# Memory keys of two attentions turned in blocks on VectorE and moved by transfers, and a residual moved ahead of a split

## The chip, the cores and the metric

The kernel runs on one core of one Trainium2 chip. Five engines of that core work from queues of their own and meet only through semaphores: TensorE (PE in the profile; its loads of the stationary operand are PEld), VectorE (DVE), ScalarE (ACT), GpSimd (POOL) and SyncE (SP), which here only issues transfers. The metric is the device time of one execution in microseconds (us).

## The reference

The program is an encoder of two layers on 256 tokens of width 1024, in float32. What matters here, for layer `i`:

```python
h = swiglu_half_step(h, ffn1_norm[i], ffn1_w_gate_up[i], ffn1_w_down[i])
z = rms_norm(h, mix_norm[i]) @ w_in[i]
z_mix, z_mem = z[..., :768], z[..., 768:]
y_mix = multiscale_pool_mixer(z_mix, ...) if i < 1 else banded_sink_attention(q, k_shared, v_shared, ...)
y_mem = memory_attention(z_mem as 4 heads of 64, mem, mem_norm[i], w_mem_kv[i], mem_q_norm[i], mem_k_norm[i])
h = h + concat([y_mix, y_mem]) @ w_out[i]
h = swiglu_half_step(h, ffn2_norm[i], ffn2_w_gate_up[i], ffn2_w_down[i])

def memory_attention(q, mem, ...):
    kv = rms_norm(mem, mem_norm_g) @ w_mem_kv       # 256 rows of memory, 4 key and 4 value heads
    q, k = rms_norm(q, q_norm_g), rms_norm(k, k_norm_g)
    logits = einsum('bshd,bmhd->bhsm', q, k) * 64 ** -0.5
    return einsum('bhsm,bmhd->bshd', softmax(logits), v)
```

Each layer thus has a memory attention, whose keys are normed per head and must stand with the head dimension on the partitions (128x512 in all) before TensorE can take the scores.

## The kernel before

Each float32 matrix product is taken as three products of rounded parts: the weights are split into a high part (a cast on ScalarE, L742) and a low part (a subtraction on VectorE, L1160), the activations likewise, and TensorE takes high x high, high x low and low x high. A 1024x512 piece of a weight matrix is two units of 512 rows, and a unit is two halves. Three buffers hold units: SP loads a half when VectorE has finished the low part of what stood there before; ScalarE, VectorE and TensorE follow through semaphores per buffer (`raw_landed`, `hi_ready`, `lo_ready`, `weights_used`). The order of the work on each engine is written out by hand, one long function per engine; an engine stands still at the first instruction whose semaphore is not there.

The stages in order are `ffn0`, `mkv0` (memory keys and values), `z0b`, `z0a` (the two column halves of `z`), the pooling, `out0`, `ffn1`, `kv` (the shared keys and values), `ffn2`, `z1a`, `mkv1`, `z1b`, the attentions, `out1`, `ffn3`. A projection runs its first 128 tokens (tile 0) over eight chunks `k` of 128 rows, three products each, then tile 1. Chunks 0 to 3 take the first unit of the weights, 4 to 7 the second; in tile 0 the product function waits at each even chunk for the low part of that half. Small work is put between chunks by a hook, a function called with `k`.

The memory keys, layer 0: VectorE copies them out of PSUM (`kv_copy`), sums their squares (`head_sums("mk0")`), GpSimd takes the roots (`head_roots`), VectorE scales (`head_scale`). TensorE then turns them by four 128x128 transposes (`turn_heads(1)`, L2044, at chunk 6 of `z0a`'s tile 0), ScalarE copies them to `mkT` with the gain (`head_copy(1)`, L925), and at chunk 0 of tile 1 TensorE takes the scores of both token tiles (`scores(0)`, `scores(1)`, L2067). VectorE takes the maxima (L1500, L1509; they need the root of the query norms `mq0`), ScalarE the exponentials, VectorE scales the probabilities (`probs_scale`, L1518 to L1527), and TensorE turns them (`turn_probs`, L2098). Between the roots of `mk0` and of `mq0` GpSimd casts three pieces of the pooling band (L707, L708).

Layer 1 is the same with `turn_heads(2)` at chunk 4 of `z1b`'s tile 1, right behind `turn_probs(3)`. Rounds 2 and 3 there are the first eight heads of the banded attention, rounds 4 and 6 its rest, 5 and 7 the memory's. VectorE's order around it is: `kv_copy` of `mkv1`'s tile 1, the split of `z1b`'s second unit, `probs_scale(2)`, `head_sums("mk1")`, `probs_scale(3)`, half a split of `out1`, `head_scale("mk1")`, the rotation of queries.

The shared keys of `kv` are already turned in another way (L1687, L720): VectorE's `transpose` turns each 32x32 block in place, and GpSimd issues 64 transfers inside the on-chip memory that carry the blocks to their partitions. Their buffers are the halves of `ycat`, `key_blocks` and `key_rows`.

At the end of the second attention (`attention_split_out`) VectorE adds the four banks of `out1` to `h` (`residual`), scales and splits them for `ffn3`, tile by tile, while TensorE turns `h` between the last chunks.

Of the kernel before, what the change touches and what calls it, by code (L numbers as in the profile page):

```python
# [11 lines left out]
ACT = mybir.ActivationFunctionType  # L12
AX = mybir.AxisListType

P = 128
D = 1024
S = 256
NT = S // P
# [4 lines left out]
HD = 64  # L23
# [4 lines left out]
MEMH = 4  # L28
# [98 lines left out]

HEADNORMS = ["mk0", "mq0", "k1", "mk1", "qa1", "qm1"]
HEADSUMS = ["mk0", "mq0", "k1", ("qa1", 0), ("qa1", 1), "mk1", ("qm1", 0), ("qm1", 1)]
HEADREADY = ["mk0", "k1", "mk1"]  # L130

HEADTS = [("mq0", 7, 1), ("mk0", 6, 0), ("mk1", 1, 3)]

QUERIES = [(0, 0), (0, 1), (1, 0), (1, 1)]
QUERY_BANK = (6, 7, 1, 3)
# [16 lines left out]
BLOCK = 32  # L152
# [44 lines left out]
def encoder_kernel(nc, a, out):  # L197

    with ExitStack() as ctx:
        def sb(name, shape, dt=F32):  # L200
            return ctx.enter_context(nc.sbuf_tensor(name, shape, dt))

        def sem(name):
            return ctx.enter_context(nc.semaphore(name))
# [11 lines left out]
        mem_blocks = z[:, :, :].rearrange("p t d -> p (t d)").rearrange("p (k t) -> p k t", t=S)  # L216
        key_blocks = ycat[:, 0, 0:NT * KVH * HD].rearrange("p (t c) -> p t c", t=NT)
        key_rows = ycat[:, 1, :].rearrange("p (n t) -> p n t", n=KVH)
        both = sb("mainT", [P, KC, 2, S], F32R)
        tr_hi = {n: sb(f"{n}T_hi", [P, KC, S], F32R) for n in ("side", "y")}  # L220
        tr_lo = {n: sb(f"{n}T_lo", [P, KC, S], F32R) for n in ("side", "y")}
# [63 lines left out]
        mem_blocks_landed = sem("mem_blocks_landed")  # L285
        mem_blocks_turned = sem("mem_blocks_turned")
        keys_landed = sem("keys_landed")
        consts_landed = sem("consts_landed")
        ident_landed = sem("ident_landed")
        gains_landed = [sem(f"gains_landed{g}") for g in range(2)]  # L290
# [229 lines left out]
        def _(sp):  # L520
# [47 lines left out]
            def load_first(k):  # L568
                sp.dma_start(w_raw[FIRST_UNIT[k // 4][0]][:, k % 4, :].rearrange("p (j f) -> p j f", j=2),
                             w_gu["ffn0"][:, k, :, 0:FB]).then_inc(first_landed[k], 16)  # L570
# [13 lines left out]
            load_first(3)  # L584
            for k in range(4, KC):
                load_first(k)
            for name, n in STAGES:
                if n == 0:
                    load_gate_up(name, 1, (1, 0) if name == "ffn0" else (0, 1))
                    if name == "ffn0":  # L590
                        sp.dma_start(ycat[:, :, :], a["mem"][0].rearrange("(t p) d -> p t d", p=P)).then_inc(mem_landed, 16)
                    load_down(name, 0)
                    with sp.Fori(2, STEPS) as i:
                        load_gate_up(name, i)
                        load_down(name, i - 1)
                    load_down(name, STEPS - 1, UNIT[name, "end"])
                    if FOLLOWING[name] is not None:
                        first_two(FOLLOWING[name])
                else:
                    for m in range(2, n):  # L600
                        load_dense(name, m)
                    first_two(FOLLOWING[name])
# [14 lines left out]
        def _(pool):  # L617
# [16 lines left out]
            def head_roots(entry):  # L634
                name, t = (entry, None) if isinstance(entry, str) else entry
                x = HEADNORMS.index(name)
                cols = slice(0, 8) if t is None else slice(8 * t, 8 * t + 8)
                pool.wait_ge(head_summed, head_no(entry))

                share, eps = (1.0, EPS * HD) if "q" in name else (1.0 / HD, EPS)  # L640
                link(nc.gpsimd.tensor_scalar(head_ms[:, x, cols], head_ss[:, x, cols], share, eps, ALU.mult, ALU.add))
                nc.gpsimd.tensor_tensor(head_rs[:, x, cols], head_ms[:, x, cols], minus_half[:, 0:8],
                                        ALU.pow).then_inc(head_scaled, 1)

            nc.gpsimd.memset(warm[:, :], 0.0).then_inc(warm_ready, 1)
            link(nc.gpsimd.memset(minus_half[:, :], -0.5))
# [55 lines left out]
            row_roots("M")  # L702
            row_roots("H2")
            head_roots("mk0")
            pool.wait_ge(consts_landed, 16 * SMALL_LOADS)
            for i in range(2):
                nc.gpsimd.tensor_copy(band0_r[i], band0[:, 2 * i:2 * i + 2, :]).then_inc(band_ready, 1)  # L707
# [15 lines left out]
            head_roots(("qa1", 0))  # L723
            head_roots(("qa1", 1))
            head_roots("mk1")
            head_roots(("qm1", 0))
            head_roots(("qm1", 1))
            row_roots("H8")
# [3 lines left out]
        def _(act):  # L732
# [184 lines left out]
            def head_copy(y):  # L917

                name, bank, g = HEADTS[y]
                if y == 0:  # L920
                    act.wait_ge(consts_landed, 16 * SMALL_LOADS)
                    act.wait_ge(ones_ready, 5)
                act.wait_ge(head_turned, y + 1)
                src, dst = ps[:, bank, :], mqT if name == "mq0" else mkT
                nc.scalar.activation(dst[:, :, :].rearrange("p n t -> p (n t)"), src, ACT.Copy,  # L925
                                     scale=head_gain_col[:, g:g + 1]).then_inc(headT_ready, 1)

            def key_copy():

                act.wait_ge(keys_landed, 16 * KVH * BLOCKS * BLOCKS)  # L930
                nc.scalar.activation(kT[:, :, :], key_rows, ACT.Copy, scale=head_gain_col[:, 2:3]).then_inc(headT_ready, 1)
# [127 lines left out]
            z_copy(0, 1, 1)  # L1059
            high_unit("out0", 0)  # L1060
            head_copy(0)
            head_copy(1)
            z_copy(0, 0, 0)
            table_of(ACT.Exp)
            exponentials(0)
# [51 lines left out]
            z_copy(1, 1, 0)  # L1117
            query_squares(1, 0)
            turned_copy(2)
            head_copy(2)  # L1120
            high_unit("out1", 1, (0,))
            query_copy(1, 0)
            z_copy(1, 1, 1)
            split("Y1", 0, 0)
            query_squares(1, 1)
            split("Y1", 1, 0)
# [18 lines left out]
        def _(dve):  # L1145
# [33 lines left out]
            def low_unit(name, m, halves=(0, 1)):  # L1179
                low(name, UNIT[name, m], unit_part(name, m)[1], halves)  # L1180
# [37 lines left out]
            def scaled_split(name, t, b):  # L1218
                scale(name, t, b)
                split(name, t, b)  # L1220
# [192 lines left out]
            def head_scale(name):  # L1413
# [4 lines left out]
                dve.wait_ge(head_scaled, head_no(name))  # L1418
                return nc.vector.tensor_tensor(v, v, rs.unsqueeze(3).to_broadcast([P, NT, nh, HD]), ALU.mult)

            def turn_pairs(v, first, tiles, tmp):

                nt, nh = v.shape[1], v.shape[2]
                x1, x2 = v[:, :, :, 0:RH], v[:, :, :, RH:ROT]
                x1_cos, x2_sin, x2_cos, x1_sin = (rope[:, first + i, tiles, :].unsqueeze(2).to_broadcast([P, nt, nh, RH])
                                                  for i in range(4))
                part = [tmp[:, i, 0:nt * nh * RH].rearrange("p (t n d) -> p t n d", t=nt, n=nh) for i in range(4)]
                nc.vector.tensor_tensor(part[0], x1, x1_cos, ALU.mult)
                nc.vector.tensor_tensor(part[1], x2, x2_sin, ALU.mult)
                nc.vector.tensor_tensor(part[2], x2, x2_cos, ALU.mult)  # L1430
                link(nc.vector.tensor_tensor(part[3], x1, x1_sin, ALU.mult))
                link(nc.vector.tensor_tensor(x1, part[0], part[1], ALU.subtract))
                return nc.vector.tensor_tensor(x2, part[2], part[3], ALU.add)
# [126 lines left out]
            def attention_split_out(name, after):  # L1560
                r = SUM_STAGES.index("out1")
                residual(r, None, 0, 0)
                low_unit(name, 0, (0,))
                split("Y1", 1, 1)
                low_unit(name, 0, (1,))
                residual(r, None, 0, 1)
                scaled_split(after, 0, 0)
                residual(r, None, 1, 0)
                scaled_split(after, 1, 0)
                scale(after, 0, 1)  # L1570
                residual(r, None, 1, 1)
                low_unit(name, 1, (0,))
                split(after, 0, 1)
                scaled_split(after, 1, 1)
                low_unit(name, 1, (1,))
# [62 lines left out]
            dve.wait_ge(mkv_ready, NT)  # L1638
            head_sums("mk0")
            low_unit("z0a", 0)  # L1640
            head_scale("mk0").then_inc(head_ready, 1)
            low_unit("z0a", 1)
            dve.wait_ge(z_ready, NT)
            head_sums("mq0")
# [54 lines left out]
            maxima(2)  # L1699
            maxima(3)  # L1700
            kv_copy(*mkv1, 1)
            low_unit("z1b", 1)
            probs_scale(2)
            dve.wait_ge(mkv_ready, 2 * NT)
            head_sums("mk1")
            probs_scale(3)
            low_unit("out1", 0, (0,))
            head_scale("mk1").then_inc(head_ready, 1)
            query_turn(1, 0)
            turned_copy(3)  # L1710
            query_sums(1, 0)
# [25 lines left out]
        def _(pe):  # L1737
# [519 lines left out]
            def memory_heads(k):  # L2257
                if k == 3:
                    pe.wait_ge(mkv_ready, NT)
                    turn_heads(0)  # L2260
                elif k == 6:
                    turn_heads(1)

            def memory_scores(k):
                if k == 0:
# [46 lines left out]
            def second_turns(k):  # L2312
                if k == 0:
                    turn_probs(2)
                elif k == 4:
                    turn_probs(3)
                    turn_heads(2)
                elif k == 6:
                    pe.wait_ge(headT_ready, 4)
                    turn_query(1, 0)  # L2320

            z1a, z1b = ("z1a", "main", "H7"), ("z1b", "main", "H7")
# [9 lines left out]
            turned_values(3)  # L2332
            pe.wait_ge(qT_ready, 3)
            scores(4)
            scores(5)

            def part_01(k):
# [56 lines left out]
```

## Time and profile before

| | |
|---|---|
| median of 3 runs | 906.36 us (906.3 to 906.68) |
| the profiled execution | 906.74 us, span 904.9 us |
| busy: PE, DVE, ACT, POOL | 899.8, 643.2, 503.2, 110.4 us (99, 71, 56, 12%) |
| granted clock of TensorE | full speed in nearly the whole span (1.0) |
| layer 0's memory attention | about 205 to 235 us of the span |
| layer 1's attentions | about 650 to 719 us |

In a row of a timeline the first number is the start in us from the span's beginning, the second how long it took, then engine, line, operation, output and input by the program's names, and shapes; `[0.76 <-ACT w_hi L742]` is idle time of that engine just before, and what ended it. Rows of one kind are merged (`x2`): the time is then from the first start to the last end. A matmul's end is modelled and overlaps the next one's start, so on PE the distance between starts is the cost. SPq is the queue in which SP issues transfers.

### The profile page before, as it was taken

What the parts mean: (1) busy time and instruction counts of PE and PEld (TensorE: products, weight loads), DVE (VectorE), ACT (ScalarE), POOL (GpSimd) and SP (SyncE); (2) the same over time, 40 slices, a digit from 0 to 9 for tenths busy, and PEclk for the clock granted to TensorE, in tenths of its full rate; (3) what the DMA queues carried; (4) which work ended last, traced back from release to release, by engine and by line L of the source; (5) the groups of instructions that cost most, each with busy time, mean ns of one, the idle gap of its engine ahead of it and who ended that gap; (6) DMA issues with size and microseconds to landing.
All of it is one profiled execution on the core that took longest, in us unless ns stands there. A gap on an engine that the chain in (4) does not pass through costs nothing.

```text
span 904.9 us, 14951 instructions
## 1 busy us (share of the span) xinstructions
PE 899.8 (99%) x4925; PEld 765.4 (85%) x4925; DVE 643.2 (71%) x1006; ACT 503.2 (56%) x753; POOL 110.4 (12%) x190
## 2 busy tenths in 40 slices
PE   9999999999999999999999999999999999999998
PEld 6888888888888888888888888888887888888887
DVE  6876567687678766566788766666888786666665
ACT  7654455565655554454564545446687764544542
POOL 2053300103000000000001930000132000000000
PEclk9999999999999999999999999999999999999999
DMA  9797665656346656565465865765443376566551
GB/s 306 257 290 225 198 193 178 188 157 215 94 139 207 212 167 204 185 190 191 130 212 162 261 202 167 217 193 171 157 141 118 93 237 220 171 212 193 169 168 46
DMA packets 140260, 168.26 MB, mean 186 GB/s; under 512 B 12520, under 2 KB 104688, under 8 KB 140224
## 3 DMA queue, kind: packets, MB, share of 16 engines
q1 hardware_dynamic: 135600, 164.67, 57.8%
q0 software_dynamic: 4448, 3.07, 1.4%
q8 instruction: 19, 0.31, 0.1%
q14 instruction: 17, 0.14, 0.1%
q10 hardware_dynamic: 176, 0.07, 0.0%
HBM read 166.19 MB, written 1.05 MB: 185 GB/s over the span
## 4 chain that ended last, share of the span: by engine, by line
PE 98%; DVE 1%; ACT 0%; issue 0%; POOL 0%; POOLq 0%
PE ps L1767 35%; PE ps L1772 18%; PE ps L1976 8%; PE ps L1974 8%; PE ps L1972 8%; PE ps L1849 5%; PE ps L1851 5%; PE ps L1850 5%; PE ps L1742 1%; PE ps L2098 1%; PE ps L1806 1%; PE ps L2182 0%; PE ps L2240 0%; PE ps L1820 0%; PE ps L2067 0%; DVE mainT L1198 0%
## 5 line engine op out<-in xcount | busy, mean ns | idle before, releaser
L1767 PE MATMUL ps<-mainT,w_hi 128*128 128x512 f32 x1376 | 467.8, 393 | 0.0
L1160 DVE TENSOR_TENSOR w_lo<-w_raw,w_hi 128x1024 fp32r<-128x1024 f32 x296 | 350.4, 1220 | 41.2 <-ACT w_hi L742 40.7
L1772 PE MATMUL ps<-mainT,w_lo 128*128 128x256 f32 x1376 | 350.4, 280 | 0.0
L742 ACT CAST w_hi<-w_raw 128x1024 fp32r<-128x1024 f32 x296 | 299.7, 1048 | 28.7 <-PE ps L1767 10.9
L1767 PEld LDWEIGHTS ps<-mainT,w_hi 128*128 128x128 f32 x1376 | 249.2, 187 | 45.8 <-DVE gate_up_f L1264 0.2
L1772 PEld LDWEIGHTS ps<-mainT,w_lo 128*128 128x128 f32 x1376 | 255.9, 189 | 13.8
L813 ACT COPY gate_up_f<-ps 128x512 f32<-128x512 f32 x88 | 51.1, 581 | 109.6 <-PE ps L1767 103.8
L1976 PE MATMUL ps<-w_hi,actT_lo 128*128 128x512 f32 x320 | 98.9, 390 | 0.0
L1974 PE MATMUL ps<-w_lo,actT_hi 128*128 128x512 f32 x320 | 98.9, 390 | 0.0
L1972 PE MATMUL ps<-w_hi,actT_hi 128*128 128x512 f32 x320 | 98.6, 389 | 0.0
L1262 DVE TENSOR_TENSOR gate_up_f<-ps,gate_up_f 128x256 f32<-128x256 f32 x88 | 37.2, 423 | 85.8 <-ACT gate_up_f L813 85.6
L819 ACT ACTIVATE gate_up_f<-gate_up_f 128x256 f32<-128x256 f32 x88 | 36.7, 418 | 106.3 <-DVE gate_up_f L1271 106.3
L1285 DVE TENSOR_TENSOR actT_lo<-gate_up_f,actT_hi 128x512 fp32r<-128x512 f32 x40 | 27.7, 691 | 64.3 <-ACT actT_hi L826 64.3
L1976 PEld LDWEIGHTS ps<-w_hi,actT_lo 128*128 128x128 f32 x320 | 60.1, 188 | 12.9
L1974 PEld LDWEIGHTS ps<-w_lo,actT_hi 128*128 128x128 f32 x320 | 60.1, 188 | 12.6
L1972 PEld LDWEIGHTS ps<-w_hi,actT_hi 128*128 128x128 f32 x320 | 60.0, 188 | 11.5
L826 ACT CAST actT_hi<-gate_up_f 128x512 fp32r<-128x512 f32 x40 | 24.8, 620 | 75.5 <-PE ps L1976 70.2
L630 POOL TENSOR_SCALAR row_ms<-row_ss 128x1 f32<-128x1 f32 x14 | 4.1, 293 | 418.4 <-ACT probs L783 418.3
L1279 DVE SCALAR_TENSOR_TENSOR gate_up_f<-gate_up_f 128x256 f32<-128x256 f32 x88 | 37.0, 421 | 22.9 <-ACT gate_up_f L819 22.9
L1271 DVE TENSOR_TENSOR gate_up_f<-gate_up_f,pT 128x256 f32<-128x256 f32 x88 | 36.4, 414 | 0.0
L1264 DVE TENSOR_TENSOR gate_up_f<-ps,gate_up_f 128x256 f32<-128x256 f32 x88 | 36.4, 413 | 0.0
L720 POOL DMA_DIRECT2D ycat<-ycat x64 | 33.8, 537 | 3.0 <-DVE ycat L1687 2.9
(243 smaller groups left out, 845.0 us busy)
## 6 DMA issues: line engine op xcount, KB each, us to landing
w_raw<-in_ffn_w_gate_up_dram SPq DMA_DIRECT2D x352, 256.0 KB, 4.0
w_raw<-in_ffn_w_down_dram SPq DMA_DIRECT2D x176, 256.0 KB, 3.5
w_raw<-in_w_in_dram SPq DMA_DIRECT2D x32, 256.0 KB, 3.5
w_raw<-in_w_out_dram SPq DMA_DIRECT2D x32, 256.0 KB, 3.4
w_raw<-in_w_mem_kv_dram SPq DMA_DIRECT2D x16, 256.0 KB, 3.3
w_raw<-in_w_kv_dram SPq DMA_DIRECT2D x8, 256.0 KB, 3.5
ycat<-in_mem_dram SPq DMA_DIRECT2D x1, 1024.0 KB, 8.7
z<-in_mem_dram POOLq DMA_DIRECT2D x32, 32.0 KB, 3.8
```

Of the source, the lines that this page charges most:

```text
L742: ins = nc.scalar.copy(half(w_hi[s], b), half(w_raw[s], b))
L813: nc.scalar.copy(gate_up_f[:, :, fb, :], ps[:, GU_BANK + 2 * fb:GU_BANK + 2 * fb + 2, S:2 * S]).then_inc(parts_copied, 1)
L1160: ins = nc.vector.tensor_tensor(half(w_lo[s], b), half(w_raw[s], b), half(w_hi[s], b).bitcast(F32), ALU.subtract)
L1262: nc.vector.tensor_tensor(silu_g[:, fb, :], ps[:, bank, 0:S], silu_g[:, fb, :], ALU.add).then_inc(gate_summed, 1)
L1767: return pe.matmul(gate_sums(fb, j)[:, :, tokens], w_hi[units[k // 4][0]][:, k % 4, cols], both[:, k, :, tokens], start=start, stop=stop)
L1772: return pe.matmul(gate_sums(fb, j)[:, 0, tokens], w_lo[units[k // 4][0]][:, k % 4, cols], both[:, k, 0, tokens], start=False, stop=False)
L1849: pe.matmul(dst, x_hi, wh, start=start, stop=False)
L1850: pe.matmul(dst, x_hi, wl, start=False, stop=False)
L1851: return pe.matmul(dst, x_lo, wh, start=False, stop=stop)
L1972: pe.matmul(dst[n], xh, wh[n], start=first and fc == 0, stop=False)
L1974: pe.matmul(dst[n], xh, wl[n], start=False, stop=False)
L1976: mm = pe.matmul(dst[n], xl, wh[n], start=False, stop=closes and (t, n) == (1, 1))
```

## The change

Both memory attentions take the way of the shared keys. `memory_key_blocks` on VectorE scales the keys and turns them in 32x32 blocks into the first half of `ycat`; SP and GpSimd each wait for that and issue eight transfers of 16 KB to the second half (SP at the start of its part for `out0` and `out1`, ahead of the rest of these weights; GpSimd behind the roots of `mk0` and `mk1`); ScalarE waits for all sixteen and copies with the gain to `mkT`. `turn_heads` and `head_copy` remain for the queries of layer 0 alone. In layer 1 VectorE's order changes: `head_sums("mk1")` goes ahead of the second unit of `z1b`, whose halves are then split with `probs_scale(2)` between them; `turn_probs(3)` goes from chunk 4 to chunk 5; ScalarE's copy of the keys goes behind `z_copy(1, 1, 1)`. At the end of the second attention, `residual(1, 0)` goes ahead of `split(0, 0)`.

```diff
-HEADTS = [("mq0", 7, 1), ("mk0", 6, 0), ("mk1", 1, 3)]
+HEADTS = [("mq0", 7, 1)]
+        memory_blocks = ycat[:, 0, 0:NT * MEMH * HD].rearrange("p (n c) -> p n c", c=P)
+        memory_rows = ycat[:, 1, 0:NT * MEMH * HD].rearrange("p (n c) -> p n c", c=P)
 # SP
+            def memory_keys(l):
+                sp.wait_ge(memory_keys_turned, l + 1)
+                for i in range(BLOCKS):
+                    for j in range(BLOCKS // 2):
+                        sp.dma_start(memory_rows[j * BLOCK:(j + 1) * BLOCK, :, i * BLOCK:(i + 1) * BLOCK],
+                                     memory_blocks[i * BLOCK:(i + 1) * BLOCK, :, j * BLOCK:(j + 1) * BLOCK]).then_inc(
+                            memory_keys_landed[l][0], 16)
             for name, n in STAGES:
+                if name.startswith("out"):
+                    memory_keys(int(name[3]))
 # GpSimd: memory_keys is the same for j in range(BLOCKS // 2, BLOCKS), on pool
             head_roots("mk0")
+            memory_keys(0)
             pool.wait_ge(consts_landed, 16 * SMALL_LOADS)
...
             head_roots("mk1")
+            memory_keys(1)
             head_roots(("qm1", 0))
 # ScalarE
+            def memory_key_copy(l):
+                for landed in memory_keys_landed[l]:
+                    act.wait_ge(landed, 16 * BLOCKS * BLOCKS // 2)
+                nc.scalar.activation(mkT[:, :, :].rearrange("p n (t c) -> p t n c", t=NT),
+                                     memory_rows.rearrange("p (t n) c -> p t n c", t=NT), ACT.Copy,
+                                     scale=head_gain_col[:, 3 * l:3 * l + 1]).then_inc(headT_ready, 1)
             head_copy(0)
-            head_copy(1)
+            memory_key_copy(0)
...
             turned_copy(2)
-            head_copy(2)
             high_unit("out1", 1, (0,))
             query_copy(1, 0)
             z_copy(1, 1, 1)
+            memory_key_copy(1)
             split("Y1", 0, 0)
 # VectorE
+            def memory_key_blocks(name):
+                link(head_scale(name))
+                nc.vector.transpose(memory_blocks.rearrange("p (t n) c -> p t (n c)", t=NT),
+                                    mkv_sb[:, :, 0:MEMH * HD]).then_inc(memory_keys_turned, 1)
                 residual(r, None, 0, 1)
-                scaled_split(after, 0, 0)
+                scale(after, 0, 0)
                 residual(r, None, 1, 0)
+                split(after, 0, 0)
                 scaled_split(after, 1, 0)
...
             low_unit("z0a", 0)
-            head_scale("mk0").then_inc(head_ready, 1)
+            memory_key_blocks("mk0")
             low_unit("z0a", 1)
...
             kv_copy(*mkv1, 1)
-            low_unit("z1b", 1)
-            probs_scale(2)
             dve.wait_ge(mkv_ready, 2 * NT)
             head_sums("mk1")
+            low_unit("z1b", 1, (0,))
+            probs_scale(2)
+            low_unit("z1b", 1, (1,))
+            memory_key_blocks("mk1")
             probs_scale(3)
             low_unit("out1", 0, (0,))
-            head_scale("mk1").then_inc(head_ready, 1)
             query_turn(1, 0)
 # TensorE
                     turn_heads(0)
-                elif k == 6:
-                    turn_heads(1)
...
                     turn_probs(2)
-                elif k == 4:
+                elif k == 5:
                     turn_probs(3)
-                    turn_heads(2)
                 elif k == 6:
-                    pe.wait_ge(headT_ready, 4)
                     turn_query(1, 0)
...
             scores(4)
+            pe.wait_ge(headT_ready, 4)
             scores(5)
```

## Rows read from the trace of the kernel before

**Rows 1.** The page's chain that ended last: share of the span by engine.

```profile
PE 98%; DVE 1%; ACT 0%; issue 0%; POOL 0%; POOLq 0%
```

**Rows 2.** Timeline of PE, layer 0 (start us, us, what, [idle before]).

```profile
220.06 0.60 PE L2044 MATMUL ps<-ident,mkv_sb 128*128 128x128 f32 x4
...
220.74 0.39 PE L1850 MATMUL ps<-w_lo,mainT 128*128 128x512 f32 x1
...
221.99 2.00 PE L2067 MATMUL ps<-mkT,mqT 64*128 64x256 f32 x16
```

**Rows 3.** Timeline of DVE, layer 0.

```profile
210.92 1.08 DVE L1419 TENSOR_TENSOR mkv_sb<-mkv_sb,head_rs 128x512 f32<-128x512 f32 x1 [1.54 <-POOL head_rs L642]
212.75 2.59 DVE L1160 TENSOR_TENSOR w_lo<-w_raw,w_hi 128x1024 fp32r<-128x1024 f32 x2 [0.76 <-ACT w_hi L742]
...
224.46 0.16 DVE L1509 SCALAR_TENSOR_TENSOR neg_max<-row_max,head_rs 128x4 f32<-128x4 f32 x1
```

**Rows 4.** Tile `ycat`: the block turn on DVE (ns min/median/max).

```profile
L1687 DVE STREAM_TRANSPOSE ycat<-kv_sb x1: 711/711/711, 494.1 to 494.1; 128x512 f32<-128x512 f32 x1
```

**Rows 5.** Line L720, DMAs of the shared keys issued on POOL.

```profile
L720 POOL DMA_DIRECT2D ycat<-ycat x64: 533/533/643, 495.1 to 528.3; - x64
...
DMA to landing us min/median/max: 1.6/3.1/4.5
```

**Rows 6.** Timeline of SP's queue, layer 1.

```profile
671.49 1.94 SPq L535 DMA_DIRECT2D w_raw<-in_w_out_dram  x4
```

**Rows 7.** Timeline of ACT, layer 0.

```profile
220.70 0.69 ACT L925 ACTIVATE mkT<-ps,head_gain_col 128x512 f32<-128x512 f32 x1 [1.69 <-PE ps L2044]
...
240.90 1.99 ACT L742 CAST w_hi<-w_raw 128x1024 fp32r<-128x1024 f32 x2
```

**Rows 8.** Timeline of POOL, layer 0.

```profile
207.20 1.10 POOL L641 TENSOR_SCALAR head_ms<-head_ss 128x8 f32<-128x8 f32 x1 [8.07 <-DVE head_ss L1411]
208.38 2.50 POOL L642 TENSOR_TENSOR head_rs<-head_ms,minus_half 128x8 f32<-128x8 f32 x1
...
212.42 0.62 POOL L708 CAST endT_hi<-shared 128x512 fp32r<-128x512 f32 x1
```

**Rows 9.** Timeline of DVE, layer 1.

```profile
668.96 0.75 DVE L1401 TENSOR_SCALAR mkv_sb<-ps,row_rs 128x512 f32<-128x512 f32 x1 [1.64 <-PE ps L1851]
670.24 2.36 DVE L1160 TENSOR_TENSOR w_lo<-w_raw,w_hi 128x1024 fp32r<-128x1024 f32 x2 [0.53 <-ACT w_hi L742]
672.52 0.16 DVE L1518 TENSOR_TENSOR den<-den,sink_p 128x8 f32<-128x8 f32 x1
...
674.16 0.69 DVE L1410 TENSOR_TENSOR gate_up_f<-mkv_sb 128x512 f32<-128x512 f32 x1
...
675.48 0.16 DVE L1518 TENSOR_TENSOR den<-den,sink_p 128x8 f32<-128x8 f32 x1
```

**Rows 10.** Timeline of PE, layer 1.

```profile
671.61 0.47 PE L1849 MATMUL ps<-w_hi,mainT 128*128 128x512 f32 x1
...
674.43 1.03 PE L2098 MATMUL ps<-ident,probs 128*128 128x128 f32 x8
675.22 0.48 PE L1849 MATMUL ps<-w_hi,mainT 128*128 128x512 f32 x1
...
678.04 1.04 PE L2098 MATMUL ps<-ident,probs 128*128 128x128 f32 x8
...
679.42 0.48 PE L1849 MATMUL ps<-w_hi,mainT 128*128 128x512 f32 x1
```

**Rows 11.** Timeline of ACT, layer 1.

```profile
683.98 0.58 ACT L799 CAST yT_hi<-ps 128x512 fp32r<-128x512 f32 x1 [0.37 <-PE ps L2140]
...
691.90 1.07 ACT L742 CAST w_hi<-w_raw 128x1024 fp32r<-128x1024 f32 x1
```

**Rows 12.** Timeline of PE at the end of the second attention.

```profile
714.55 0.40 PE L1851 MATMUL ps<-w_hi,yT_lo 128*128 128x512 f32 x1
```

**Rows 13.** Timeline of DVE at the end of the second attention.

```profile
714.99 0.69 DVE L1297 SCALAR_TENSOR_TENSOR h<-ps,h 128x512 f32<-128x512 f32 x1
```

More of the change, by code:

```diff
@@ L129 @@
 HEADSUMS = ["mk0", "mq0", "k1", ("qa1", 0), ("qa1", 1), "mk1", ("qm1", 0), ("qm1", 1)]
-HEADREADY = ["mk0", "k1", "mk1"]
-HEADTS = [("mq0", 7, 1), ("mk0", 6, 0), ("mk1", 1, 3)]
+HEADREADY = ["k1"]
+HEADTS = [("mq0", 7, 1)]
 QUERIES = [(0, 0), (0, 1), (1, 0), (1, 1)]
@@ L287, in encoder_kernel @@
         keys_landed = sem("keys_landed")
+        memory_keys_turned = sem("memory_keys_turned")
+        memory_keys_landed = [[sem(f"memory_keys_landed{l}_{queue}") for queue in ("sp", "pool")] for l in range(2)]
         consts_landed = sem("consts_landed")
@@ L643, in head_roots, with memory_keys @@
                                         ALU.pow).then_inc(head_scaled, 1)
+            def memory_keys(l):
+                pool.wait_ge(memory_keys_turned, l + 1)
+                for i in range(BLOCKS):
+                    for j in range(BLOCKS // 2, BLOCKS):
+                        pool.dma_start(memory_rows[j * BLOCK:(j + 1) * BLOCK, :, i * BLOCK:(i + 1) * BLOCK],
+                                       memory_blocks[i * BLOCK:(i + 1) * BLOCK, :, j * BLOCK:(j + 1) * BLOCK]).then_inc(
+                            memory_keys_landed[l][1], 16)
             nc.gpsimd.memset(warm[:, :], 0.0).then_inc(warm_ready, 1)
```

## The prediction

> **What bounds the kernel now.** I read the page's chain of waits first: 98% of what ended last is TensorE's own work, 1% VectorE's and nothing ScalarE's, GpSimd's or a transfer's [rows 1]. So time goes only where TensorE has one instruction fewer, or waits longer. I then read the timelines of all queues around the two memory attentions, since all edits lie there, and asked at each point of TensorE's order what it waits for and by how little the waited-for thing is early. All sums are against the profiled execution: span 904.9 us, 906.74 us with what lies around it. The median of the runs shown, 906.36, is 0.38 lower; a difference worked out here is added to that median.
>
> **Layer 0: what TensorE loses.** The four transposes of `turn_heads(1)` begin at 220.06, and the second product behind them at 220.74 [rows 2]: 0.68 us for them and one product. Twelve products take 2.82, 671.61 to 674.43 [rows 10]: 0.235 each, so the transposes cost 0.68 - 0.235 = 0.45 us, all on the path. Gone: **-0.45**.
>
> **Layer 0: do the new keys come in time?** The scores began at 221.99 with TensorE never idle ahead of them [rows 2]; 0.45 earlier is 221.54. `head_scale` of `mk0` ends at 210.92 + 1.08 = 212.00 [rows 3]. The block turn is the instruction that the shared keys already use, of the same 128x512: 0.71 us [rows 4], to 212.75 with a start of 0.04. VectorE's next row begins at 212.75 after 0.76 of idleness for ScalarE [rows 3], so this turn is free. The first transfer of the shared keys was issued at 495.10, 0.29 after its turn's end at 494.81 [rows 4, 5], and each issue took 0.533. Those carry 8 KB in 64 runs of 128 bytes; the new ones carry 16 KB in 128 such runs, an operation that this trace does not have. I take 0.533, the nearest row; the upper end is twice that, since the runs double. GpSimd's eighth is then issued at 212.75 + 0.29 + 7 x 0.533 = 216.77. SP issues four loads in 1.94 us, 0.485 each [rows 6], so its eight are out sooner. Landing takes 1.6, 3.1 or 4.5 us (least, median, most) [rows 5]: 218.4, 219.9 or 221.3. ScalarE's copy of the turned keys takes 0.69 today, out of PSUM [rows 7]; I take the same out of SBUF, so it has to begin by 221.54 - 0.69 = 220.85. The median is 0.95 early, the slowest 0.4 late, and with doubled issues (3.7 more) the median would be 2.8 late. I take **0** and keep +0.4 and +2.8 for the range; below 0 there is nothing, as the scores follow products that start no earlier than the 0.45 already counted.
>
> The page "DMA: Bandwidth & Descriptors" of the Trainium skill (Anatomy of one DMA) speaks against so many small transfers: some 2.0 us fixed each, and bytes over 436 GB/s. For 16 KB that makes an estimate of 2.04 us; by it the last one lands at 218.8 and nothing waits. The trace's 3.1 is the larger.
>
> **Layer 0: what the wait on GpSimd holds up.** Behind the wait and the eight issues stand the three casts of the band and the root of `mq0`. GpSimd is free at 216.77 + 0.53 = 217.30. The casts ran from 210.88 to 212.42 + 0.62 = 213.04 [rows 8], 2.16 in all: now to 219.46. The root of `mk0`, which ran beside VectorE's weight splits as this one now will, took 207.20 to 210.88 = 3.68 [rows 8]: to 223.14. It is needed by the negated maximum at 224.46 - 0.45 = 224.01 [rows 3]. Margin 0.87: cost 0, and up to 2.9 if the issues double.
>
> The page "SBUF — State Buffer" of the Trainium skill (Who interferes with whom) says that a VectorE instruction with two inputs in SBUF and a GpSimd instruction that reads SBUF block each other, and whoever starts first goes on. The trace agrees for the 3.68 us root, which stands beside such splits. By that rule the casts, which now meet VectorE's splits too, could take longer than 2.16; the second rival below has that.
>
> SP holds the third unit of `out0` behind its wait and eight issues, some 3 us; its cast by ScalarE comes at 240.90 [rows 7]. Cost 0.
>
> **Layer 1: what TensorE loses.** The second set of transposes stands behind `turn_probs(3)`: both together 678.04 to 679.42, 1.38 us, against 674.43 to 675.22, 0.79, for `turn_probs(2)` alone [rows 10]. Gone: **-0.59**. Moving `turn_probs(3)` from chunk 4 to 5 adds nothing.
>
> **Layer 1: what VectorE now does first.** This decides the forecast. Today the second unit of `z1b` is split right behind `kv_copy`: both halves from 670.24 to 672.60, 1.18 each, so the first is ready at 671.42 [rows 9], and TensorE's chunk 4 starts on it at 671.61, 0.19 later [rows 10]. That is already the last thing to come. The change puts `head_sums("mk1")` ahead of the first half and `probs_scale(2)` between the halves. `kv_copy` ends at 668.96 + 0.75 = 669.71; the sums take 674.16 to 675.48 = 1.32 [rows 9], so the first half runs from about 671.06 to 672.24, and chunk 4 starts at 672.43: 0.82 late. `probs_scale(2)` takes 672.52 to 674.16 = 1.64 [rows 9]: the second half runs from 673.88 to 675.06, and chunk 6 starts at 675.25. Chunks 6 and 7 take half of 2.82, so `turn_probs(2)` starts at 676.66 instead of 674.43: **+2.23**. Nothing hides this: TensorE has nothing else in its order between chunk 4 and that point, and the probabilities it used to wait for there are then long ready. Below it, 0 (if TensorE did not wait for these halves; no gain, as both only come later); above it, 2.6 (if both halves also take longer beside GpSimd's root, as `head_scale` did with its 1.08).
>
> **Layer 1: the rest.** `head_scale` and the block turn follow at 675.06, 0.7 to 1.1 and 0.71: keys turned at 676.5 to 676.9. The eighth issue on GpSimd comes at 676.9 + 0.29 + 3.73 = 680.9, landed by 682.5 to 685.4. ScalarE's key copy now stands between its copy of `z` and its split of `Y1`, ahead of which it was idle 0.37 [rows 11]. With the path 2.23 - 0.59 = 1.64 later that split is due at 683.98 + 1.64 = 685.62, so the key copy (0.6 of it between neighbours) costs about 0.6 - 0.37 = 0.2 there, and VectorE's split and maxima behind it pass on some of that: **+0.15**; 0 below, +1 above if the keys land last. The root of `qm1` on GpSimd waits out the eight issues until 681.4, before its sums come. SP holds the third unit of `out1` from 671.49 [rows 6] to about 681; it is cast at 691.90 [rows 11], and 1.64 later now: 0.
>
> **The end of the second attention.** The last product of the sum that the moved residual adds ends at 714.55 + 0.40 = 714.95 [rows 12], and the residual starts at 714.99 [rows 13]. It waits for TensorE and not for the split; moving it gains at most 0.04. I take **0**.
>
> **Sum:** -0.45 - 0.59 + 2.23 + 0.15 = +1.34 us, so 908.08 for a profiled execution, and 906.36 + 1.34 = **907.7** as median.
>
> **Rivals.**
> - *The order on VectorE does not bind*, because the halves come early enough after all. For it: the trace shows no idle time of TensorE at chunk 4 today [rows 10]. Against it: 1.32 + 1.64 us are put ahead of a half that had no margin. Then only the transposes go: 906.36 - 1.04 = 905.3. Chance 0.1.
> - *The new wait on GpSimd and the transfers hold up layer 0's softmax*, on top of the forecast: the scores wait for keys landing after 220.85, or the maximum for the root of `mq0` after 224.01. It decides from 0.95 us of delay on the first and 0.87 on the second. For it: the doubled size, landings up to 4.5 us, GpSimd slowed beside VectorE. Against it: both margins at median prices. Price 0.4 to 2.8: 908.1 to 910.5, near 908.9 at its middle. This is the slower side. Chance 0.17.
> - *Layer 1's keys land last*, at 685.4 and later, and ScalarE, which stands at them ahead of the split of `Y1`, passes the full delay on: +1 instead of +0.15, 908.5. Chance 0.05.
>
> **How the numbers follow.** Forecast 0.68, rivals 0.1, 0.17, 0.05. What can be told from no change is about 0.2%, 1.8 us: up to 908.17 is the same. The forecast's own range is 907.1 to 908.4, with about a sixth of it above 908.17 (0.11); the second rival lies almost wholly above (0.16) and the third mostly (0.03): slower 0.30. The most that can be won is the two sets of transposes and the small gaps, under 1.8: faster 0.03. Same 0.67. The range 906.2 to 909.2 leaves out the first rival and the far half of the second.
>
> **What would show it.** Right: TensorE idle ahead of two products in the first tile of `z1b`, some 0.8 and 1.3 us, released by VectorE's weight split; no transposes out of `mkv_sb`; layer 0's scores some 0.45 earlier with no idle time ahead. Wrong: no idle time in `z1b`; idle time ahead of layer 0's scores or of `turn_probs(0)`, released by a landing or by the negated maximum; TensorE waiting behind ScalarE's key copy in layer 1; a residual at the end that starts over 0.1 us closer to its products.

## The result: 1.4 us slower, as forecast

The changed kernel takes 907.86 us (median of 19 runs, 907.62 to 908.36 without one disturbed run), the kernel before 906.43 (19 runs, 906.21 to 906.94): a ratio of 1.0016, 95% interval 1.0009 to 1.0022. The difference is clear of the scatter, and it stays under the 0.2% (1.8 us) that the prediction counts as the same. The forecast was 907.7. The profiled execution has a span of 906.3 us and 908.09 with what lies around it, against 904.9 and 906.74: +1.35, where the sum said +1.34. The terms are compared one by one below; they agree less closely than their sum.

The page's chain for the kernel after, where VectorE has one point more than in [rows 1] and TensorE one less:

```profile
PE 97%; DVE 2%; issue 0%; ACT 0%; POOL 0%; POOLq 0%
```

TensorE's waits in the kernel after, by line and releaser (us in total, times, longest). The first row is new; the kernel before has the other two alone, with the same times:

```profile
PE ps L1891 <- DVE w_lo L1194: 1.9, 2, 1.1
PE ps L2282 <- POOL probs L669: 1.3, 1, 1.3
PE ps L1848 <- DVE mainT L1232: 0.7, 1, 0.7
```

**Layer 0.** TensorE after, from the transposes that both kernels have (those of `mq0`) to the scores, and the first of the two rows in the kernel before:

```profile
217.38 0.60 PE L2086 MATMUL ps<-ident,z 128*128 128x128 f32 x4
...
221.36 2.00 PE L2109 MATMUL ps<-mkT,mqT 64*128 64x256 f32 x16
```

```profile
217.54 0.60 PE L2044 MATMUL ps<-ident,z 128*128 128x128 f32 x4
```

Before, the scores began 4.45 us behind those transposes (221.99 in [rows 2] less 217.54); after, 3.98. That is -0.47, with no idle time ahead of them. The 0.16 between the first rows is no effect of the change: nearly all of it (0.14) is there already at TensorE's wait for `mainT` in the first stage (14.04 against 14.18).

VectorE, then ScalarE, GpSimd and SP's queue in layer 0 after. They answer to [rows 3], [rows 7] and [rows 8]:

```profile
210.79 0.69 DVE L1453 TENSOR_TENSOR mkv_sb<-mkv_sb,head_rs 128x512 f32<-128x512 f32 x1 [1.54 <-POOL head_rs L657]
211.52 0.71 DVE L1458 STREAM_TRANSPOSE ycat<-mkv_sb 128x512 f32<-128x512 f32 x1
212.60 2.58 DVE L1194 TENSOR_TENSOR w_lo<-w_raw,w_hi 128x1024 fp32r<-128x1024 f32 x2 [0.37 <-ACT w_hi L768]
...
223.83 0.16 DVE L1549 SCALAR_TENSOR_TENSOR neg_max<-row_max,head_rs 128x4 f32<-128x4 f32 x1
```

```profile
218.75 0.72 ACT L958 ACTIVATE mkT<-ycat,head_gain_col 128x512 f32<-128x512 f32 x1
```

```profile
212.53 4.44 POOL L665 DMA_DIRECT2D ycat<-ycat  x8 [1.77 <-DVE ycat L1458]
216.96 0.63 POOL L732 CAST actT_hi<-shared 128x512 fp32r<-128x512 f32 x1
...
218.79 1.05 POOL L656 TENSOR_SCALAR head_ms<-head_ss 128x8 f32<-128x8 f32 x1
219.92 2.52 POOL L657 TENSOR_TENSOR head_rs<-head_ms,minus_half 128x8 f32<-128x8 f32 x1
```

```profile
212.26 5.24 SPq L596 DMA_DIRECT2D ycat<-ycat  x8
```

The block turn is free. Half of it takes the time in which VectorE would have waited for ScalarE (0.37 of idleness is left of 0.76); the other half comes from the scaling ahead of it, which took 0.69 instead of 1.08. The key copy ended at 219.47, 1.9 ahead of the scores. It began 0.60 behind ScalarE's instruction before it, the distance of instructions that wait for nothing, but the last transfer had landed only 0.03 earlier (SP's eighth, issued at 216.89, landed at 218.72): the margin lies behind the copy and not ahead of it. The root of `mq0` was out at 222.44, 1.4 ahead of the negated maximum.

The same kernel's transfers, from issue to landing (median us):

```profile
ycat<-ycat SPq DMA_DIRECT2D x16, 16.0 KB, 1.8
ycat<-ycat POOLq DMA_DIRECT2D x16, 16.0 KB, 1.7
```

**Layer 1.** VectorE and TensorE after, against [rows 9] and [rows 10]:

```profile
668.37 0.75 DVE L1435 TENSOR_SCALAR mkv_sb<-ps,row_rs 128x512 f32<-128x512 f32 x1 [1.65 <-PE ps L1893]
669.16 0.69 DVE L1444 TENSOR_TENSOR gate_up_f<-mkv_sb 128x512 f32<-128x512 f32 x1
669.88 0.69 DVE L1445 TENSOR_REDUCE head_ss<-gate_up_f 128x8 f32<-128x512 f32 x1
670.49 1.21 DVE L1194 TENSOR_TENSOR w_lo<-w_raw,w_hi 128x1024 fp32r<-128x1024 f32 x1
...
672.05 1.29 DVE L1567 TENSOR_TENSOR probs<-probs,den 128x512 f32<-128x512 f32 x2
673.26 1.22 DVE L1194 TENSOR_TENSOR w_lo<-w_raw,w_hi 128x1024 fp32r<-128x1024 f32 x1
...
689.20 1.22 DVE L1540 TENSOR_REDUCE row_max<-ps 128x4 f32<-128x1024 f32 x1 [0.20 <-issue]
```

```profile
671.85 0.47 PE L1891 MATMUL ps<-w_hi,mainT 128*128 128x512 f32 x1 [0.80 <-DVE w_lo L1194]
...
674.54 0.51 PE L1891 MATMUL ps<-w_hi,mainT 128*128 128x512 f32 x1 [1.06 <-DVE w_lo L1194]
...
676.04 1.04 PE L2140 MATMUL ps<-ident,probs 128*128 128x128 f32 x8
...
686.38 1.03 PE L2109 MATMUL ps<-mkT,shared 64*128 64x256 f32 x8
```

Read the two fences together: each product with an idle time ahead starts just behind the end of a half split (0.15 behind 671.70 and 0.06 behind 674.48), and what stands between `kv_copy` and these halves on VectorE is the sums and `probs_scale(2)`. At the first product of `z1b` TensorE was 0.59 ahead of the kernel before (668.17 against 668.76; VectorE's `kv_copy` shows the same, 668.37 against 668.96); at `turn_probs(2)` it is 1.61 behind (676.04 against 674.43). The order costs **+2.2**.

ScalarE in layer 1 after, and the moved residual on VectorE at the end:

```profile
684.52 0.71 ACT L958 ACTIVATE mkT<-ycat,head_gain_col 128x512 f32<-128x512 f32 x1
685.13 0.58 ACT L825 CAST yT_hi<-ps 128x512 fp32r<-128x512 f32 x1
```

```profile
716.43 0.69 DVE L1331 SCALAR_TENSOR_TENSOR h<-ps,h 128x512 f32<-128x512 f32 x1 [1.40 <-PE ps L1893]
```

### The profile page after: what moved, and what is told of

Same layout as the page of the kernel before. It is cut to its first block, busy times and chain, and to the rows that moved or that the text cites. A ratio compares the mean times of both kernels' runs of the same rounds, so it can differ in the third digit from the quotient of the medians.

```text
span 906.3 us, 14971 instructions
## 1 busy us (share of the span) xinstructions
PE 899.3 (99%) x4917; PEld 764.9 (84%) x4917; DVE 644.5 (71%) x1008; ACT 503.1 (56%) x753; POOL 120.9 (13%) x206
## 3 DMA queue, kind: packets, MB, share of 16 engines
HBM read 166.19 MB, written 1.05 MB: 185 GB/s over the span
## 4 chain that ended last, share of the span: by engine, by line
PE 97%; DVE 2%; issue 0%; ACT 0%; POOL 0%; POOLq 0%
PE ps L1809 35%; PE ps L1814 18%; PE ps L2018 8%; PE ps L2016 8%; PE ps L2014 8%; PE ps L1891 5%; PE ps L1893 5%; PE ps L1892 5%; PE ps L1784 1%; PE ps L2140 1%; PE ps L1848 1%; PE ps L2282 0%; PE ps L2224 0%; DVE w_lo L1194 0%; PE ps L1862 0%; DVE row_max L1540 0%
```

## The experiments

Theory A is the forecast's: the three kinds of edit add up, and the whole loss lies in VectorE's order ahead of the second unit of `z1b`. Theory B puts the loss into the transfers and the engines that issue or await them.

**e1, the order alone.** The kernel before with only VectorE's order of the kernel after; the keys are still turned on TensorE.

```
-            low_unit("z1b", 1)
-            probs_scale(2)
             dve.wait_ge(mkv_ready, 2 * NT)
             head_sums("mk1")
+            low_unit("z1b", 1, (0,))
+            probs_scale(2)
+            low_unit("z1b", 1, (1,))
+            head_scale("mk1").then_inc(head_ready, 1)
             probs_scale(3)
             low_unit("out1", 0, (0,))
-            head_scale("mk1").then_inc(head_ready, 1)
```

> The kernel before, with nothing changed but VectorE's order ahead of z1b's second unit: the sums of mk1 first, then the first half of the split, probs_scale(2), the second half, head_scale(mk1), probs_scale(3). The turning stays on TensorE. Theory A (the cost of the change is this order): TensorE idle about 0.8 us ahead of chunk 4 and 1.1 to 1.3 ahead of chunk 6 of z1b's tile 0, released by VectorE's weight split; the median about 2.1 us above before, near 908.5. Theory B (the cost lies in the new way of the keys: sixteen transfers, the waits on SP and GpSimd, the key copy ahead of the split of Y1): the same as before, 906.4.

908.57 us, ratio 1.0021 (1.0012 to 1.0030). TensorE's waits in e1 have the row of the kernel after, to the digit:

```profile
PE ps L1850 <- DVE w_lo L1160: 1.9, 2, 1.1
```

With no transfer and no block turn the loss is there, 2.1 us of it. Theory B falls for the main term.

**e8, layer 0 alone.** The kernel before with the new way for `mk0` only (block turn, 16 transfers, copy; no `turn_heads` for it); layer 1 and the end as before.

```
-            head_scale("mk0").then_inc(head_ready, 1)
+            memory_key_blocks("mk0")
...
-                elif k == 6:
-                    turn_heads(1)
```

> The kernel before with the new way of the keys in layer 0 alone (block turn, eight transfers on SP and eight on GpSimd, ScalarE's copy); layer 1 and the end as before. Theory A: the four transposes go and nothing waits for the keys: 0.45 us less than before, near 905.95. Theory B: the transfers and waits cost something here: at or above 906.4.

906.02 us, ratio 0.9994 (0.9985 to 1.0003): -0.44 by the medians of that session (906.46 for before). Its trace has the scores 3.98 us behind the transposes of `mq0` (217.14 to 221.12), as the kernel after, against 4.45 before: -0.47. The interval includes no change, so it is the trace that carries this term and not the time alone.

**e3, the halves together.** The kernel after, with `probs_scale(2)` behind both halves; the sums stay ahead of them.

```
             head_sums("mk1")
-            low_unit("z1b", 1, (0,))
+            low_unit("z1b", 1)
             probs_scale(2)
-            low_unit("z1b", 1, (1,))
             memory_key_blocks("mk1")
```

> The changed kernel with the two halves of z1b's second unit split one right behind the other again; the sums of mk1 stay ahead of them and probs_scale(2) goes behind. Theory A: the idle 0.8 us ahead of chunk 4 stays, the 1.1 us ahead of chunk 6 goes (the second half is ready some 0.4 us before it is due); about 1.35 us less than the changed kernel, near 906.5. Theory B: as the changed kernel, 907.9.

906.54 us, ratio 1.0000 (0.9991 to 1.0009). Of the two waits one is left, the one that the sums make:

```profile
PE ps L1890 <- DVE w_lo L1194: 0.8, 1, 0.8
```

So `probs_scale(2)` between the halves costs 907.86 - 906.54 = 1.3 of the 2.2 (medians of two sessions, in which the kernel before had 906.43 and 906.46), and the sums the rest.

**e2, the whole old order.** The kernel after, with VectorE's order of before: both halves first, the sums behind `probs_scale(2)`, and the keys scaled and turned last, behind half a split of `out1`.

```
+            low_unit("z1b", 1)
+            probs_scale(2)
             dve.wait_ge(mkv_ready, 2 * NT)
             head_sums("mk1")
-            low_unit("z1b", 1, (0,))
-            probs_scale(2)
-            low_unit("z1b", 1, (1,))
-            memory_key_blocks("mk1")
             probs_scale(3)
             low_unit("out1", 0, (0,))
+            memory_key_blocks("mk1")
```

> The changed kernel with VectorE's old order in layer 1: both halves of z1b's second unit, probs_scale(2), the sums of mk1, probs_scale(3), half a split of out1, and only then the scaling and the block turn of the keys. Theory A: no idle time in z1b (2.2 us less), but the keys are turned some 3.4 us later, at about 679.2, and land at about 685; ScalarE stands at them ahead of the split of Y1 from about 682.5, and TensorE waits some 1.5 us at scores(5) and some 1.3 more behind it: near 908.2, with the idle time at another place. Theory B: the idle time of z1b stays or no new wait appears at scores(5).

910.49 us, ratio 1.0043 (1.0029 to 1.0057). The direction was right and the size was not. `z1b` waits for nothing any more, but the keys are turned at 678.23, issued to 684, and land too late, the last at 686.62. ScalarE, TensorE, and the granted clock (the column behind the busy times) around it, in e2:

```profile
686.64 0.72 ACT L958 ACTIVATE mkT<-ycat,head_gain_col 128x512 f32<-128x512 f32 x1 [4.03 <-DMA ycat<-ycat]
```

```profile
687.42 2.08 PE L2108 MATMUL ps<-mkT,shared 64*128 64x256 f32 x8 [2.88 <-ACT mkT L958]
```

```profile
685.00:690.00 5.00, 2.58 (x9) 1.69 (x10) 1.98 (x9) 3.14 (x5) 0.67 (x1) 0.73 0.73 232
```

Eight scores take 2.08 instead of the 1.03 at 686.38 in the kernel after, and the first three products behind them 1.39 (689.42 to 690.81) instead of 0.81: having stood idle for 2.88 us, TensorE went on at the lower of its two levels, 1.2 GHz (granted clock 0.50 from 687.4 to 689.4, and 1.00 again from 690.8 on). The lateness at the scores is 687.42 - 685.37 (the same scores in the kernel before) = 2.05; 1.05 and 0.58 of lower clock make it 3.68, and the profiled executions differ by 910.41 - 906.74 = 3.67. The expectation had the keys landing at about 685, and it had counted a wait without what the clock adds. This also shows what the early turn of the keys is for: 16 transfers cannot be started as late as TensorE's transposes could.

**e4, the sums by tile.** The kernel after; halves together as in e3, and the sums of the first tile in the idle time that VectorE has ahead of the second `kv_copy`, so that only half of them stands ahead of the split.

```
+            def head_sums_of(name, t):
+                v = head_view(name)[:, t, :, :]
...
             maxima(3)
+            dve.wait_ge(mkv_ready, NT + 1)
+            head_sums_of("mk1", 0)
             kv_copy(*mkv1, 1)
             dve.wait_ge(mkv_ready, 2 * NT)
-            head_sums("mk1")
-            low_unit("z1b", 1, (0,))
+            head_sums_of("mk1", 1)
+            low_unit("z1b", 1)
             probs_scale(2)
-            low_unit("z1b", 1, (1,))
             memory_key_blocks("mk1")
```

> The changed kernel with both halves of z1b's second unit together again, and the sums of mk1 taken by tile: tile 0's in the 1.65 us in which VectorE stands idle ahead of kv_copy of tile 1, tile 1's (half the elements) behind that copy, where VectorE waits 0.5 us for ScalarE's cast anyway. The keys are turned as early as in the changed kernel. Theory A: idle time ahead of chunk 4 at most 0.3 us, none ahead of chunk 6; about 2.0 us less than the changed kernel, near 905.8, and so 0.6 below the kernel before. Theory B: as the changed kernel, 907.9.

905.74 us, ratio 0.9991 (0.9982 to 1.0000), the fastest of all, though the interval just reaches no change. VectorE in e4: two pieces of 0.42 fill what was idle time, and 0.87 of it is left; below it the wait that remains on TensorE:

```profile
666.87 0.42 DVE L1452 TENSOR_TENSOR gate_up_f<-mkv_sb 128x256 f32<-128x256 f32 x1
667.32 0.42 DVE L1453 TENSOR_REDUCE head_ss<-gate_up_f 128x4 f32<-128x256 f32 x1
668.61 0.75 DVE L1435 TENSOR_SCALAR mkv_sb<-ps,row_rs 128x512 f32<-128x512 f32 x1 [0.87 <-PE ps L1904]
```

```profile
PE ps L1902 <- DVE w_lo L1194: 0.3, 1, 0.3
```

**e5, the residual alone.** The kernel before with the end of the second attention as in the kernel after.

```
-                scaled_split(after, 0, 0)
+                scale(after, 0, 0)
                 residual(r, None, 1, 0)
+                split(after, 0, 0)
```

> The kernel before with the residual ahead of the split at the end of the second attention, and nothing else. The residual waits for TensorE's sum and not for the split: the same time as before, 906.4, within 0.1 us. If the split did hold it up: up to 0.3 us less, and the idle time of TensorE ahead of the turn of h (about 715.5) gone.

906.58 us, ratio 1.0001 (0.9992 to 1.0010). In e5 as in the kernel after, VectorE now stands idle for the residual's products:

```profile
714.83 0.69 DVE L1297 SCALAR_TENSOR_TENSOR h<-ps,h 128x512 f32<-128x512 f32 x1 [1.40 <-PE ps L1852]
```

**e6, the key copy later.** e4, with ScalarE's key copy of layer 1 behind its first split of `Y1`.

```
-            memory_key_copy(1)
             split("Y1", 0, 0)
+            memory_key_copy(1)
             query_squares(1, 1)
```

> As e4_split_sums (sums by tile, halves together), with ScalarE's key copy of layer 1 moved behind the split of Y1's first quarter. If the key copy holds up that split and the maxima behind it: 0.1 to 0.3 us less than e4_split_sums, near 905.6. If it only moves the wait to scores(5), which need the copy: the same as e4_split_sums, 905.8.

906.13 us, ratio 0.9995 (0.9986 to 1.0004): no gain on e4, which had 0.9991 in another session. The copy now delays ScalarE's squares, VectorE waits for those (the row of e6 below), and TensorE then 0.22 us for a weight split of `out1`:

```profile
684.75 0.19 DVE L1478 TENSOR_TENSOR gate_up_f<-z,rope 128x32 f32<-128x32 f32 x1 [0.45 <-ACT gate_up_f L1002]
```

**e7, all 16 transfers of layer 0 on GpSimd.** The kernel after; SP issues none of them in layer 0. This asks from what delay the second rival decides.

```
-                    for j in range(BLOCKS // 2):
+                    for j in range(BLOCKS // 2 if l == 1 else 0):
                         sp.dma_start
...
-                    for j in range(BLOCKS // 2, BLOCKS):
+                    for j in range(BLOCKS // 2 if l == 1 else 0, BLOCKS):
                         pool.dma_start
```

> The changed kernel with all sixteen transfers of layer 0 issued on GpSimd and none on SP; layer 1 unchanged. It doubles the time that GpSimd is held there, and puts the last landing some 4.4 us later, at about 222.6. The changed kernel had its copy of the keys ready about 1.9 us before the scores and the root of mq0 some 1.4 us before the negated maximum. If these margins are all there is: the scores 2.0 us later, the root up to 1.0 more: 2.0 to 3.0 above the changed kernel, 909.9 to 910.9. If GpSimd's hold costs nothing: 907.9.

913.89 us, ratio 1.0082 (1.0066 to 1.0097), slower than expected. GpSimd, SP's queue and TensorE in e7, then the landing of these 16 transfers and the granted clock:

```profile
212.69 8.78 POOL L665 DMA_DIRECT2D ycat<-ycat  x16 [1.77 <-DVE ycat L1459]
...
223.56 1.66 POOL L657 TENSOR_TENSOR head_rs<-head_ms,minus_half 128x8 f32<-128x8 f32 x1
```

```profile
208.31 13.59 SPq L539 DMA_DIRECT2D w_raw<-in_w_out_dram  x12
```

```profile
225.56 3.58 PE L2110 MATMUL ps<-mkT,mqT 64*128 64x256 f32 x16 [3.95 <-ACT mkT L959]
```

```profile
DMA to landing us min/median/max: 1.9/3.0/3.8
```

```profile
220.00:225.00 5.00, 1.61 (x8) 0.99 (x6) 1.06 (x1) 0.21 (x1) 4.83 (x8) 1.00 0.66 218
```

The second rival exists: with the issue twice as long TensorE does wait for the keys. Two things made it dearer than expected. The transfers landed in 3.0 us (median; the last in 3.85) instead of 1.7 to 1.8: SP, which still waits for the turn but has no issues of its own behind it, issued weights of `out0` in the same stretch, from 214.09 and from 219.95. The transfers issued around these times took 2.9 to 3.9, those issued between (218.75 and 219.29) 2.1. That the loads slow them is read from this pattern; no run has sixteen transfers on GpSimd without the loads. And the scores took 3.58 instead of 2.00 at the lower clock level (granted clock 0.50 from 226 to 228), behind 3.95 us of idleness. The root of `mq0`, out at 225.22, was not what the path waited for; the keys were.

## Why the prediction was right, step by step

| step | predicted us | measured us |
|---|---|---|
| layer 0, transposes gone | -0.45 | -0.47 |
| layer 0, keys and GpSimd's root in time | 0 | 0 (margins 1.9 and 1.4) |
| layer 1, order ahead of the second unit of `z1b` | +2.23 | +2.20 |
| layer 1, transposes gone | -0.59 | -0.60 |
| ScalarE's key copy and what follows | +0.15 | +0.44 |
| residual at the end | 0 | 0 (e5) |

The measured terms make +1.57; less the 0.16 by which this execution started earlier, that is +1.41. TensorE's last product comes 1.47 later than before (903.26 against 901.79), and what follows that product takes 0.1 less: +1.35. So a part of how closely the sums agree is chance: the term of the key copy was forecast 0.3 too small, and the early start and the shorter end, which are no effects of the change, take nearly as much away. The medians, 1.43 apart, lie between.

**The order.** The forecast had chunk 4 at 672.43 and chunk 6 at 675.25 in the times of the kernel before. Measured were 671.85 and 674.54, in an execution that led by 0.59 there: 672.44 and 675.13. e1 shows that the order alone makes it; e3 and e4 take it away in two steps, of which the first removes what `probs_scale(2)` costs and the second more than half of what the sums cost (0.8 to 0.3). The first rival, that the order does not bind, is refuted. The bound of 2.6 above this term rests on a misreading: `head_scale`'s 1.08 stood beside GpSimd's casts (210.85 to 213.04) and not beside the root, which had ended at 210.88. The root of `mk1` did run beside the first half (670.66 to 673.48), and the halves took 1.21 and 1.22.

**The transposes.** From `turn_probs(2)` to `scores(5)` the path lost 1.61 - 1.01 = 0.60 of its lateness (686.38 against 685.37), and of TensorE's work nothing but `turn_heads(2)` went there.

**The margins in layer 0** were larger than worked out, for two reasons that partly cancel. Landing was overrated: 1.7 to 1.8 us against the 3.1 taken from the shared keys' transfers. The estimate of 2.04 us by the Trainium skill ("DMA: Bandwidth & Descriptors", Anatomy of one DMA) came nearer to this than the row of before; in e7, beside weight loads, the median was 3.0. Issue was underrated: GpSimd's was 0.555 against 0.533, SP's 0.655 (5.24 for eight) against 0.485 for a weight load. Twice the runs did not double it. But SP's eight, which the prediction had out sooner, were the last to land, 218.72 against 218.15 for GpSimd's.

**GpSimd's work behind the transfers.** The casts took 1.74 us (216.96 to 218.70) against 2.16 before. Before, the second of the three took 1.07 and stood beside `head_scale`, which itself took 1.08; after, the two stand apart, and the cast takes 0.60 and the scaling 0.69. VectorE's splits, which the forecast saw beside the casts, began at 218.54 and met only their last 0.16 us. So the casts, which by the rule of the Trainium skill ("SBUF — State Buffer", Who interferes with whom) could have become longer, hardly met a split, and the trace can't say. The root of `mq0` did meet one, and there the trace agrees: it took the 3.65 that the forecast had taken for it (3.68, from the root of `mk0`). In the kernel before, where it began ahead of the splits, the same root took 1.92:

```profile
218.07 0.20 POOL L641 TENSOR_SCALAR head_ms<-head_ss 128x8 f32<-128x8 f32 x1 [5.04 <-DVE head_ss L1411]
218.35 1.64 POOL L642 TENSOR_TENSOR head_rs<-head_ms,minus_half 128x8 f32<-128x8 f32 x1
```

In e7, with VectorE idle beside it, it took 1.94 (223.28 to 225.22).

**The step that was too small** is the end of layer 1. From `scores(5)` to the product behind `turn_probs(4)`, in the kernel before, in e4 and in the kernel after (there with the weight split that the product at 691.81 waits for):

```profile
685.37 1.03 PE L2067 MATMUL ps<-mkT,shared 64*128 64x256 f32 x8
...
691.64 0.48 PE L1849 MATMUL ps<-w_hi,yT_hi 128*128 128x512 f32 x1
```

```profile
684.74 1.03 PE L2120 MATMUL ps<-mkT,shared 64*128 64x256 f32 x8
...
691.15 0.48 PE L1902 MATMUL ps<-w_hi,yT_hi 128*128 128x512 f32 x1
```

```profile
690.54 1.22 DVE L1194 TENSOR_TENSOR w_lo<-w_raw,w_hi 128x1024 fp32r<-128x1024 f32 x1
```

```profile
691.81 0.50 PE L1891 MATMUL ps<-w_hi,yT_hi 128*128 128x512 f32 x1
...
693.09 0.48 PE L1891 MATMUL ps<-w_hi,yT_hi 128*128 128x512 f32 x1
```

That is 6.27, 6.41 and, from 686.38 on, 6.71 us. So the key copy by itself, as e4 has it, costs 0.14, as worked out. The other 0.30 goes with VectorE's pause of 0.20 at 689.20, for which the trace shows no releaser: e3, which has the pause, takes 6.71 too. With the pause VectorE's split ends at 691.76, and TensorE, which had time to spare for it before, starts its product 0.05 behind it. The pause is there in the kernel after, e2, e3 and e7, and absent in the kernel before, e1, e4, e5, e6 and e8. What makes it is open. e6 shows that the copy can't be had for nothing by moving it behind the split.

**The second rival** has a mechanism that exists, as e7 shows, but not at this delay: it took a further 4 us of issue to bring it about, and then it cost 6. (The middle of its price, 0.4 to 2.8, is 1.6, and so 909.3 and not 908.9.) **The third** did not come in: the key copy at 684.52 follows `z` with no wait. e2 shows that it comes with a turn of the keys 3 us later.

## What to carry to other kernels

Where TensorE has no idle time, taking its transposes away is worth their time (here 0.47 and 0.60 us by the traces), and the helper's work has to be put where its engine waits: e4 gains what the change lost by doing half the sums in idle time and leaving the weight split whole. Before putting work ahead of a split that feeds the bounding engine, find out how early that split is; here it had no time to spare, and 1.3 and 1.6 us put ahead of its halves cost 2.2. Transfers in place of an on-chip turn are cheap only while something covers issue and landing, some 7 us here from the turn to the landed keys; a wait that uncovers them costs the clock as well.

## What the runs showed of the hardware

- Behind idle times of TensorE of 2.88 us (e2) and 3.95 us (e7) the next matmuls ran at the lower level: 2.08 us for 1.03 us of scores, 3.58 for 2.00. The granted clock was 0.50 there. Behind idle times of 0.80 and 1.06 (the kernel after, e1) none did, and the clock stayed at 1.00 (668 to 680). The Trainium skill ("TensorE: Matmul & The Clock Gate", What's actually happening) tells of a lower clock behind idleness, and the traces agree.
- The same 16 KB transfers landed in 1.7 to 1.8 us with little beside them (DMA share 0.29, 53 GB/s, the kernel after from 214 to 218) and in 3.0 where weight loads were under way (DMA share 0.66, 218 GB/s, e7's window from 220 to 225).
- SP took 0.655 us to issue a 16 KB transfer of 128 runs and 0.485 for a 256 KB weight load (0.59 in the kernel after, eight in 4.70 from 217.54): the time of an issue does not follow the bytes.
- VectorE's scaling of the keys, with both inputs in the on-chip memory, took 1.08 us beside GpSimd's casts (before, layer 0) and 0.69 without them (after), and the second of the casts 1.07 against 0.60. GpSimd's root of `mq0` took 3.65 us behind the start of a weight split (after), 1.92 when it started first (before) and 1.94 with VectorE idle (e7).
